# Where later tiles read their weight slabs: a bf16 copy in DRAM written back from SBUF in the first tile

## What was changed

`wb` grows from 16 to 34 slabs. In tile 0 every slab is loaded from `wcat`. After GpSimd has issued load n it waits until slab n-2 has landed in SBUF, and issues a write of it to `wb` if it is one of the 34 and of tile 0. Load n waits, beside TensorE, for the write of slab n-4 out of the same buffer. Later tiles load all 34 slabs from `wb`. The casts are gone.

```diff
-    wb_d = TT(nc.dram_tensor("wb", [16 * 128, 4096], BF16, kind="Internal"), 4096)
+    wb_d = TT(nc.dram_tensor("wb", [34 * 128, 4096], BF16, kind="Internal"), 4096)
...
+    def kept_row(n):
+        key = slab_list[n][0]
+        return SLABS.index(key[0]) if key[0] in SLABS and key[1] == 0 else -1
+
+    def keep_slab(e, n):
+        row = kept_row(n) if n >= 0 else -1
+        if row >= 0:
+            e.wait_ge(*slab_at(slab_list[n][0]))
+            e.dma(wb_d.a(row * 128 * 4096, [1, 4096]), slabs[n % NSLAB].a(0)).then_inc(*mark("wb%d_out" % (n % NSLAB), row, by=16))
...
             if n >= NSLAB:
                 e.wait_ge(*filled(*slab_end.get(slab_list[n - NSLAB][0], ())))
+                if kept_row(n - NSLAB) >= 0:
+                    e.wait_ge(*at("wb%d_out" % (n % NSLAB), kept_row(n - NSLAB)))
...
                 src, row = wcat_d, index
-                row_ = SLABS.index(key[0]) - 18 if key[0] != "M" else -1
-                if row_ >= 0 and (key[1] or row_ >= 8):
-                    src, row = wb_d, row_
-                    e.wait_ge(*at("wb%d_out" % (row % 2), row))
+                if key[0] in SLABS and key[1]:
+                    src, row = wb_d, SLABS.index(key[0])
+                    e.wait_ge(*at("wb%d_out" % (slab_no[(key[0], 0)] % NSLAB), row))
                 e.dma(slabs[n % NSLAB].a(0), src.a(row * 128 * 4096, [1, 4096])).then_inc(*mark("slab%d_in" % (n % NSLAB), *key, by=16))
+            keep_slab(e, n - 2)
             loaded[0] = n + 1
-
-    def cast_slab(e, row):
-        ...
-        e.dma(wb_d.a(row * 128 * 4096, [1, 4096]), wcat_d.a((22 + row) * 128 * 4096, [1, 4096])).then_inc(*mark("wb%d_out" % (row % 2), row, by=16))
...
-        if t == 0 and s % 2 == 0:
-            cast_slab(e, 8 + s // 2)
-        if t == 1 and s < 12 and s % 3 < 2:
-            cast_slab(e, s // 3 * 2 + s % 3)
```

## The computation

```python
def layer(x, ...):
    h = rmsnorm(x, norm_w)
    proj = h @ w_in                      # 1024 -> 12320 columns
    u_pool, z_pool, z_ssd, xbc, dt, q, z_att, gates = split(proj)
    y_pool = pool_mixer(u_pool) * silu(z_pool)
    y_ssd  = rmsnorm(ssd_scan(silu(conv(xbc)), dt) * silu(z_ssd))
    y_att  = attention(q, mem_k, mem_v) * silu(z_att)
    merged = (sigmoid(g0) * (y_pool @ w_pool_out) + sigmoid(g1) * (y_ssd @ w_ssd_out)
              + sigmoid(g2) * (y_att @ w_att_out))
    return x + merged @ w_out            # then a final rmsnorm
```

## The kernel as it stood

| | before |
|---|---|
| median of 3 runs | 1854.64 us (1848.42 to 1903.54) |
| span of the profiled execution | 1850.5 us; cores 1821.5 to 1850.5 us |
| busy PE / DVE / ACT / POOL | 80% / 55% / 47% / 29% |
| HBM read / written | 359.71 / 55.02 MB |
| weight loads from `wcat` / from `wb` / casts | 84 / 62 / 16 |
| chain that ended last: PE / DMA / DVE | 46% / 20% / 11% |

### Its profile

How to read it: one execution, slowest core, us unless ns; L and a number is a source line. 1 busy time by engine, 2 the same in 40 slices (tenths; PEclk the granted TensorE clock), 3 DMA queues, 4 the chain that set the end, 5 groups by cost and what they waited for, 6 DMA issues and landing times.

```text
span 1850.5 us, 32424 instructions; the slowest of 8 cores (1821.5 to 1850.5 us)
## 1 busy us (share of the span) xinstructions
PE 1485.9 (80%) x10050; PEld 781.5 (42%) x10050; DVE 1023.5 (55%) x1650; ACT 863.7 (47%) x1665; POOL 541.3 (29%) x748
## 2 busy tenths in 40 slices
PE   2889889777788788768678878977688888888886
PEld 1445455433334444444233444434344444445544
DVE  4456765463477577412236777743347767745343
ACT  3555665342156566444025666633335656643421
POOL 3122334211423134310112323443312313444311
PEclk9899999888799899889888999988898989999988
DMA  9597978863289779477987444367866454458865
GB/s 188 107 173 125 153 136 137 175 160 123 71 191 147 128 121 166 115 152 175 205 212 142 81 92 92 92 184 208 225 174 157 97 92 92 103 148 234 254 187 194
DMA packets 129814, 277.79 MB, mean 150 GB/s; under 512 B 14560, under 2 KB 87584, under 8 KB 110432
## 3 DMA queue, kind: packets, MB, share of 16 engines
q0 software_dynamic: 32320, 187.25, 51.9%
q1 hardware_dynamic: 97328, 88.47, 15.8%
HBM read 359.71 MB, written 55.02 MB: 224 GB/s over the span
## 4 chain that ended last, share of the span: by engine, by line
PE 46%; DMA 20%; DVE 11%; issue 11%; ACT 7%; SPq 2%; POOL 2%; DVEq 1%; ACTq 0%; POOLq 0%
PE psb L102 38%; PE psb L101 5%; DMA slab<-wcat 4%; PE psb L105 4%; DMA ssm_s<-s_h0n 4%; DVE cacc L130 3%; DMA slab<-cv 3%; DMA slab<-ck 2%; SPq L152 2%; DMA slab<-wb 2%; DMA s_h0n<-sts 1%; DVE t L120 1%; ACT E L117 1%; ACT p L117 1%; DVE hst L120 1%
## 5 line engine op out<-in xcount | busy, mean ns | idle before, releaser
L102 PE MATMUL psb<-hT,slab 128*128 128x512 bf16 x2560 | 615.9, 393 | 28.1 <-DVE CBm L120 12.8
L102 PEld LDWEIGHTS psb<-hT,slab 128*128 128x128 bf16 x2560 | 252.3, 101 | 330.3 <-issue 72.9
L130 DVE SCALAR_TENSOR_TENSOR cacc<-cext,cwT,cacc 128x512 f32<-128x512 f32 x288 | 231.7, 812 | 29.3 <-ACT cext L117 8.7
L120 POOL TENSOR_TENSOR xdd<-xdt,ecd 128x512 bf16<-128x512 bf16 x64 | 69.0, 1079 | 375.4 <-DVE xdt L120 253.4
L102 PE MATMUL psb<-slab,hT 128*128 128x512 bf16 x512 | 131.0, 407 | 30.0 <-DMA slab<-wcat 19.5
L130 DVE SCALAR_TENSOR_TENSOR MT<-E,CBm 128x512 bf16<-128x512 f32 x128 | 102.4, 811 | 92.5 <-ACT E L117 90.9
L117 ACT ACTIVATE gt<-psb 128x512 f32<-128x512 f32 x96 | 56.5, 597 | 204.2 <-PE psb L102 204.2
L102 PE MATMUL psb<-ysT,slab 128*128 128x512 bf16 x512 | 122.1, 398 | 5.5 <-DMA slab<-wb 5.5
L117 ACT ACTIVATE cacc<-psb,cbT,cwT 128x512 f32<-128x512 f32 x96 | 74.9, 780 | 82.2 <-PE psb L102 76.0
L120 DVE TENSOR_TENSOR s_h0n<-s_h0n,psb 128x512 f32<-128x512 f32 x64 | 42.7, 683 | 113.9 <-POOL s_h0n L120 60.8
L120 POOL TENSOR_TENSOR s_h0n<-s_h0n,s_cdg 128x512 f32<-128x512 f32 x64 | 67.8, 1067 | 105.3 <-ACT s_h0b L117 101.2
(11 more groups left out here) (329 smaller groups left out, 2801.4 us busy)
## 6 DMA issues: line engine op xcount, KB each, us to landing
slab<-wcat POOLq DMA_DIRECT2D x84, 1024.0 KB, 13.3
slab<-wb POOLq DMA_DIRECT2D x62, 1024.0 KB, 7.9
wb<-wcat POOLq DMA_DIRECT2D x16, 1024.0 KB, 15.8
s_h0n<-sts SPq DMA_DIRECT2D x64, 256.0 KB, 5.9
ssm_s<-s_h0n SPq DMA_DIRECT2D x64, 256.0 KB, 6.2
xt<-xp SPq DMA_DIRECT2D x22, 512.0 KB, 7.4
slab<-ck POOLq DMA_DIRECT2D x8, 1024.0 KB, 13.9
slab<-cv POOLq DMA_DIRECT2D x8, 1024.0 KB, 14.9
```

The source lines that it names most:

```text
L102: return self.e.matmul(out, lhsT=lhsT, rhs=rhs, start=start, stop=stop)
L120: return Dry() if self.e is None else self.e.tensor_tensor(out=out, in0=in0, in1=in1, op=op)
L130: return Dry() if self.e is None else self.e.scalar_tensor_tensor(out=out, in0=in0, scalar=scalar, in1=in1, op0=op0, op1=op1)
```

## Expected

The prediction took TensorE to bound the kernel on average, with casting weight loads only briefly the last wait. It summed 1854.6 - 21 + 7 + 8 = 1848.6 us, say 1849, with a range of 1824 to 1874 us.

## Measured

Slower: a run takes 1.6% more time than it did.

The changed kernel took 1893.36 us, median of 6 runs (1872.01 to 2004.25), beside 1847.09 us for the kernel before (6 runs). These medians hold some runs in which one die ran at a lower clock; without those the ratio is 1.0163, with a 95% interval of 1.0102 to 1.0225. The change made the kernel about 30 us slower, which is outside the range that was forecast. Whether the loss is above 2% the interval leaves open.

What follows compares the result with a forecast made beforehand.

Steps and rivals of the forecast that it cites:

- 7 us of new slab waits: Tile 0's merge: eight loads turned casting (38 us) and about 14 write-backs (35 us) cost TensorE only 7 us.
- a DMA share of 0.94 over the stage: Tile 0's merge: the stage's DMA share was to rise from 0.55 to near 0.94 of 190 us.
- The start: Opening: GpSimd waits for slab 1, moving the first norm root from 20.17 to about 32 us; counted as 8 us lost.
- 21 us from lighter loads in the later tiles: Later tiles: 16 us fewer TensorE waits for casting loads, plus 5 us at the seam behind tile 0.
- 5 us of relief: Crowded seam behind tile 0, DMA share 0.92: 5 us gained beside the 16 us of casting-load waits.
- The prediction's path to the slower side: GpSimd's waits and tile 0's filled queue reach TensorE whole (12 and 35 us); later slab waits become other waits: 1895 us.
- the 2.5 us of the prediction: Software queue: the assumed price of one write-back; about 14 of them were to add 35 us in tile 0's merge.

## Review

### Why the prediction was wrong

**The main cause of the measured outcome is DMA traffic in tile 0's merge**, the stage with the gates and output projections. The write-backs of a megabyte per slab, together with eight loads that became casting ones, lengthened the stage by 23 us, from 180.7 to 204.0. With the start mended, the stage took 207.0 us; with the stores also cut to 64 of 4096 columns 188.8, with the eight loads in bf16 instead 192.2, and with both 181.8, with every wait of the stores still in the program. The two parts overlap: alone they give 18.2 and 14.8 us, together 25.2.

The forecast was 0.3% faster, and 1.6% slower was measured. Two of its terms were too small on the side of the cost and one too large on the side of the gain.

**The step that failed** said that the filled queue of the merge would bring "7 us of new slab waits". It cost 23 us, and not through slabs. The load on the engines was forecast roughly: a DMA share of 0.94 over the stage, where 0.80 was measured over the stage's own length (0.88 from 340 to 480 us), against 0.54 before. The harm was put on the wrong transfers. On no core did TensorE wait for a weight slab between the first merge matmul and the first output projection. In the first 7 us of the projection such waits were 1.0 us before and 2.3 us after, as a mean of the cores. Over the run TensorE's waits for weight slabs fell, from 21.8 to 7.0 us for casting loads and from 15.0 to 12.0 us for bf16 ones. What suffered were small transfers of SyncE's queue, which carry no weights. The sample branch stores its scan result of 256 KB four times from one buffer, and ScalarE waits for each landing. The landing took 3.7 us in the median before and 10.5 us after, and the four fillings of the buffer stretched from 25.75 to 39.72 us on the chain that ended last. The loads of the sample's conv history took 11.1 us where they took 5.8. TensorE's waits behind these two grew by 17.3 us (mean of the cores), of 20.9 us by which all its waits in the stage grew. The runs show that the traffic carries the loss, and that the store's landing is back at 3.9 us when the stage is back at 181.8 us. That these two round trips are most of the way by which it does so is read from waits and the chain: no run gave the store a second buffer.

The Trainium skill, "DMA: Bandwidth & Descriptors", section "Queues, rings and completion order", states that each DMA engine serves in turn the queues that have work for it, a whole packet at a time. By that rule SyncE's small stores share the engines with the megabyte transfers of GpSimd's software queue. The trace agrees as far as it goes: the landing rose from 3.7 to 10.5 us while SyncE's own queue carried no more (9.42 MB after, 13.04 MB before, from 335 to 545 us). The turns themselves are not seen in it.

**The start was right in mechanism and a little small.** The prediction said that GpSimd would wait for slab 1 ahead of the first norm root and that the root would move from 20.17 to about 32 us, worth 8 us. The root came at 33.03 us and the first slab matmul 11.3 us later than before. Putting the roots ahead of the first two write-backs brought the matmul back to 38.5 us, from 50.5. But only 7 us of it were left at the last output projection, and the whole time did not separate (1.0137 times the time before, against 1.0163).

**The gain was mis-sized.** The prediction counted 21 us from lighter loads in the later tiles. From tile 0's output projection to tile 3's it took 1269.7 us before and 1261.7 after: 8 us. Tile 1's seam and fill, where 5 us of relief were expected beside the waits for casting loads, took 247.1 us before and 246.8 after, though the DMA share in the window from 610 to 760 us fell from 0.76 to 0.21. With the slab there sooner, TensorE waited for something else. In the seams and fills of tiles 1 to 3 together (mean of the cores) its waits for casting loads fell from 16.6 to 3.9 us, but those for ScalarE's decay tile `E` rose from 40.1 to 48.1 us, and all its waits only fell from 103.2 to 101.4 us. Freed DMA time bought little where transfers were not the last wait. It did buy time in tile 2's merge, which streams the sample state through DRAM (178.8 to 169.8 us in the middle core, 5.5 us by the median starts), and the prediction had not counted on that. Why that stage gained, with its own slab loads unchanged, was not tested.

**The waits of the stores**, which the prediction saw only at the start, have a share elsewhere too. With the roots first and every later store reading a constant tile, so that its traffic stays and its waits go, the way from the first slab matmul to the merge was 6.8 us shorter, and the merge 7 to 9 us. With the traffic cut and the waits kept, the merge was as before the change, but TensorE still waited 2.0 us for GpSimd's `xdd` on the way to it, where it did not wait before. So the main loss needs the traffic. How much of it is passed on through the waits is left open. The kernel relieved of both parts of the traffic took 0.9948 times the time before (0.9915 to 0.9981), but it leaves out nearly all of the write-backs, so it shows where the loss came from and is not a version to use.

The prediction's path to the slower side put 35 us on tile 0 as a whole and 12 us on the start, and gave 1895 us. That this is close to the measured 1893.36 us is luck in part: the terms that it names add up to 1901.6 us, and the runs give the merge's cost to small transfers, not to a slab queue that reaches TensorE whole. What happened, from the medians of the starts of each stage, is 11.3 us at the start, 2.8 in the fill and 23.8 in the merge, less 8.0 later: 29.9 us.

### What to carry to other kernels

Before adding bulk traffic to a stage, list the small transfers whose landing someone waits for there, above all round trips through DRAM out of a single buffer: here they paid first for the filled DMA engines, though they were on another queue than the bulk traffic, and the bytes and busy shares of the profile did not show it. Bytes saved are worth time only in stages where a transfer is the last wait; price them by those waits, and check what the engine waits for next. A store that follows a load needs a wait for the landing, so in an engine that works in order it belongs behind whatever others are waiting for: here the order moved the first slab matmul by 12 us.

### What the runs showed of the hardware

- A casting load of a slab cost about three times the DMA time of a plain one (estimates below), though the queue counts 1 MB for either; it reads twice as much, 2 MB of fp32. Before, 116 casting transfers and 62 plain ones filled 960 us. After, the queue moved more (206.12 against 187.25 MB) in less busy time, 798 us. An estimate from the first 130 us before (85 us for 12.65 MB) is 7 us of all 16 engines for a casting slab, and by it about 2.3 us for a plain load. From 335 to 545 us after, the queue was busy 60.7%, 127 us, with 12 casting loads, one plain load and 13 write-backs, so a write-back took an estimated 3.1 us. Over the whole run the same sum, with 54 casting loads (38 of weights, 16 of the cache) and 108 plain ones taken from 798 us, gives about 5 us, so by either estimate the 2.5 us of the prediction was too little.
- With the engines at a share of 0.88, a plain store of 256 KB on the other queue took up to 16.3 us to land; at 0.57 it took at most 5.5 us.
